# One gather of 8 KB expert rows for u and v, with repeated token rows and weights for two picks at a time

### What does this kernel compute?

```python
def block(xt):                                   # 128 tokens x 1024
    q = (xt @ w_query).reshape(T, Hh, 2, PEER_HALF)
    s = jnp.einsum('thpc,pnc->thpn', q, sub_keys)
    sv, si = lax.top_k(s, K)                     # K = 16 of 128, both halves
    ...
    eidx = jnp.take_along_axis(cidx, fi, axis=-1)
    g = jax.nn.softmax(fv, axis=-1)
    ue = expert_u[eidx]                          # rows of 1024 float32
    ve = expert_v[eidx]
    act = jax.nn.gelu(jnp.einsum('td,thkd->thk', xt, ue), approximate=False)
    return jnp.einsum('thk,thkd->td', g * act, ve)
```

### What was edited?

The host lays u and v side by side, so that one row of 8 KB holds both of an expert. One gather brings 128 such rows, 8 tokens by 16 picks, into one slot of a ring of six (three pairs of slots); it takes the place of one u gather and one v gather. Since a partition now holds token m of eight, TensorE repeats the rows of x 16 times by a matmul with a 0/1 tile (make_x), and ScalarE copies them to SBUF (copy_x), two tiles for every eight slots. The dot of a slot uses the u half. Gelu is taken for each pair of slots; two VectorE instructions for a pair write its weights into a masked tile (weigh), and TensorE adds the v halves of the pair to two of the four 32-row parts of the sum (sum_pair). GpSimd reuses the two slots after that sum. The gates are turned together with the indices (turn, copy_turned). The heads are taken in fours: pairs go round heads 0 to 3, then 4 to 7. Some small tiles move into other storage, and ScalarE loads a function table where it is needed.

```diff
-RING_U = 5
-SET = 4
-RING_V = 2 * SET
+RING = 6
+PAIRS = LAST * PH * TOPK // 2
+TILE_PAIRS = PH * TOPK // 2
...
+def of_pair(q):
+    T, j = q // TILE_PAIRS + 1, q % TILE_PAIRS
+    return T, 4 * (j // 32) + j % 4, j % 32 // 8, j % 8 // 4
...
-            def gather_u(G, k):
...
-                wait(pool, dotted, n - RING_U + 1)
...
-            def gather_v(G, k):
...
-                    wait(pool, summed_sets, n - 1)
...
+            def gather(q, e):
+                T, h, r, p = of_pair(q)
+                s = 2 * q + e
+                col = h * TOPK + 4 * (2 * p + e) + r
+                pool.indirect_dma_start(out=ring[:, s % RING, :, :].rearrange("p a d -> p (a d)"), out_offset=None,
+                                        in_=expert_uv, in_offset=bass.IndirectOffsetOnAxis(
+                                            ap=idx[T % 2][:, col:col + 1], axis=0)).then_inc(landed[s % RING], 16)
+            for q in range(PAIRS):
...
+                    pool.wait_ge(idx_ready, head_of(T, h) + 1)
+                wait(pool, summed_pairs, q - RING // 2 + 1)
+                gather(q, 0)
+                gather(q, 1)
...
+            def copy_x(v, e):
+                act.wait_ge(x_made, 2 * v + e + 1)
+                wait(act, dotted, 8 * v - 1 + e if v > 0 else 0)
+                copy(x_rep[e][:, :], x_new[:, :, :].rearrange("p a b -> p (a b)")).then_inc(x_ready, 1)
...
+            def gelu(q):
+                a = 2 * (q % 4)
+                act.wait_ge(dotted, 2 * q + 2)
+                wait(act, lw_ready, q - 3)
+                held[0] = "gelu"
+                nc.scalar.activation(glu[:, a:a + 2], dots[:, a:a + 2], ACT.Gelu).then_inc(glu_ready, 1)
...
+            def weigh(q):
+                T, h, r, p = of_pair(q)
+                dve.wait_ge(glu_ready, q + 1)
+                wait(dve, summed_pairs, q - 1)
+                for e in range(2):
+                    a, col = 2 * (q % 4) + e, h * TOPK + 4 * (2 * p + e) + r
+                    last = STT(lw[:, q % 2, e, :], place[:, 24 - 8 * r:56 - 8 * r], glu[:, a:a + 1],
+                               gate[T % 2][:, col:col + 1].broadcast_to([P, 32]), ALU.mult, ALU.mult)
+                last.then_inc(lw_ready, 1)
+            def dot(s):
+                q, e = s // 2, s % 2
+                if s % 8 < 2:
+                    dve.wait_ge(x_ready, 2 * (s // 8) + e + 1)
+                dve.wait_ge(landed[s % RING], 16 * (s // RING + 1))
+                u = ring[:, s % RING, 0, :]
+                nc.vector.tensor_tensor_reduce(u, u, x_rep[e][:, :], 1.0, 0.0, ALU.mult, ALU.add,
+                                               dots[:, 2 * (q % 4) + e:2 * (q % 4) + e + 1]).then_inc(dotted, 1)
...
+                    s = (T - 1) * SLOTS + n
+                    if 0 <= s < 2 * PAIRS:
+                        dot(s)
+                    if s % 2 == 0 and 0 <= s // 2 - 1 < PAIRS:
+                        weigh(s // 2 - 1)
...
+            def make_x(v, e):
+                T, r, p = of_visit(v)
+                c = 2 * p + e
+                pe.wait_ge(xs_ready, T)
+                wait(pe, x_ready, 2 * v + e)
+                for i in range(2):
+                    last = mm(x_new[:, i, :], repeat[32 * c:32 * c + 32, r, :],
+                              xs[32 * c:32 * c + 32, 512 * i:512 * i + 512])
+                last.then_inc(x_made, 1)
...
+            def sum_pair(q):
+                T, h, r, p = of_pair(q)
+                pe.wait_ge(lw_ready, q + 1)
...
+                for i in range(2):
+                    for e in range(2):
+                        c = 2 * p + e
+                        last = mm(acc[32 * c:32 * c + 32, i, :], lw[:, q % 2, e, :],
+                                  ring[:, (2 * q + e) % RING, 1, 512 * i:512 * i + 512],
+                                  q % TILE_PAIRS in (0, 4), h == PH - 1 and r == 3)
+                last.then_inc(summed_pairs, 1)
...
+                    v, o = j // 8 + 1, j % 8
+                    if o in (2, 7) and 0 <= v < PAIRS // 4:
+                        make_x(v, o // 7)
+                    if j % 2 == 1 and 0 <= (j - 3) // 2 < PAIRS:
+                        sum_pair((j - 3) // 2)
```

More of the change, by code:

```diff
@@ L87, in later_at, with head_of @@
     return min(5, period(M) - 1)
+def head_of(T, h):
+    return (T - 1) * PH + h
 def tile_of_head(G):
@@ L95, in slots, with heads_turned, route_begins, of_visit @@
 def slots(T):
[L97 to L107, removed]
+    return SLOTS if T <= LAST else 8
+def heads_turned(M):
+    return head_of(M - 1, 4) if M > 1 else 0
+def route_begins(T, n):
+    early, late = divmod(n - 84, 10), divmod(n - 4, 14)
+    if 0 <= early[0] < 4 and T < LAST:
+        yield head_of(T + 1, early[0]), early[1]
+    if 0 < early[0] < 5 and early[1] < 4 and T < LAST:
+        yield head_of(T + 1, early[0] - 1), early[1] + 10
+    if 0 <= late[0] < 4 and 0 < T <= LAST:
+        yield head_of(T, 4 + late[0]), late[1]
+def of_pair(q):
+    T, j = q // TILE_PAIRS + 1, q % TILE_PAIRS
+    return T, 4 * (j // 32) + j % 4, j % 32 // 8, j % 8 // 4
+def of_visit(v):
+    T, h, r, p = of_pair(4 * v)
+    return T, r, p
 class Links:
@@ L126, in program @@
 def program(nc, xT, xn_in, w_in, w_out, w_queryT, sub_t, mlstm_w, gain_cols, g_final,
-            gate_bias, expert_u, expert_v, out):
+            gate_bias, expert_uv, out):
     with ExitStack() as ctx:
@@ L151, in program @@
         top = 0
-        for name, n in (("ring_u", RING_U * D), ("ring_v", RING_V * D), ("arena", 3080), ("keys", MIX),
+        for name, n in (("ring", RING * 2 * D), ("arena", 3080), ("keys", MIX),
                         ("vals", MIX), ("cso", 3 * MIX), ("vx", MH * (MD + 1))):
@@ L160, in part @@
             return work[:, a:b]
-        ring_u = part("ring_u").rearrange("p (s d) -> p s d", s=RING_U)
-        ring_v = part("ring_v").rearrange("p (s d) -> p s d", s=RING_V)
+        ring = part("ring").rearrange("p (s a d) -> p s a d", s=RING, a=2)
         arena = part("arena")
@@ L228, in program @@
         square_out = at(0, 1024)
+        square_junk = at(1536, 512).bitcast(BF16)
+        y = at(2048, 1024)
         hx = at(2048, 1024)
-        y = sb("y", [P, D])
         n2T = sb("n2T", [P, KC, P])
+        xs = sb("xs", [P, D])
+        repeat = sb("repeat", [P, 4, P])
+        x_rep = [sb(f"x_rep{i}", [P, D]) for i in range(2)]
         w_qk = sb("w_qk", [P, 2, MH, MD])
@@ L235, in program @@
         g_fin = sb("g_fin", [P, D])
-        chosen = [sb(f"chosen{i}", [P, NJ], I32) for i in range(2)]
-        idx_v = [sb(f"idx_v{i}", [P, NJ], I32) for i in range(2)]
+        idx = [sb(f"idx{i}", [P, NJ], I32) for i in range(2)]
         gate = [sb(f"gate{i}", [P, NJ]) for i in range(2)]
[L240 to L244, removed]
+        gate16 = sb("gate16", [P, TOPK])
+        gate_sum, gate_inv = sb("gate_sum", [P, 1]), sb("gate_inv", [P, 1])
+        dots, glu = sb("dots", [P, 8]), sb("glu", [P, 8])
         c_spread = sb("c_spread", [P, P])
-        lw = sb("lw", [P, P * 4])
+        g_spread = sb("g_spread", [P, P])
+        lw = sb("lw", [P, 2, 2, 32])
+        place = sb("place", [P, 56])
         in_eight = sb("in_eight", [P, 8])
@@ L361, in program @@
         act_turn = sem("act_turn")
[L363 to L369, removed]
+        landed = [sem(f"landed{i}") for i in range(RING)]
+        dotted, summed_pairs = sem("dotted"), sem("summed_pairs")
+        res_in, acc_read, squares_ready, yrs_ready, y_ready, out_stored = (
+            sem("res_in"), sem("acc_read"), sem("squares_ready"), sem("yrs_ready"), sem("y_ready"),
             sem("out_stored"))
-        lw_all = lw[:, :]
-        lw_diagonal = bass.AP(lw_all.tensor, lw_all.offset, [list(lw_all.ap[0]), [128, 4], [40, 4], [1, 8]])
-        square_junk = subT[:, :, :].bitcast(BF16).rearrange("p a b -> p (a b)")
         block = ctx.enter_context(nc.Block())
@@ L502, in load_y @@
             def load_y(T):
-                sp.wait_ge(dotted, T * NJ)
+                sp.wait_ge(n2T_done, min(T + 1, LAST))
                 sp.wait_ge(h_stored, 16 * T)
-                wait(sp, out_stored, 16 * (T - 1))
-                sp.dma_start(y[:, :], res_dram[T]).then_inc(res_in, 16)
+                sp.dma_start(y, res_dram[T]).then_inc(res_in, 16)
             def store_y(T):
                 sp.wait_ge(y_ready, T)
-                sp.dma_start(out[(T - 1) * P:T * P, :], y[:, :]).then_inc(out_stored, 16)
+                sp.dma_start(out[(T - 1) * P:T * P, :], y).then_inc(out_stored, 16)
             load_mix(0)
@@ L545, in _ @@
                 pool.memset(tile[:, :], value)
-            pool.memset(neg_blk[:, :, :], -1.0)
-            pool.memset(lw[:, :], 0.0)
+            pool.memset(neg_one[:, :], -1.0)
+            pool.memset(place[:, :], 1.0)
+            pool.memset(repeat[:, :, :], 0.0)
             pool.iota(iota_i[:, :], [[1, TOPK]], base=0, channel_multiplier=0)
@@ L591, in _ @@
[L591 to L600, removed]
```

(206 more changed lines are left out.)

188 lines of the change are left out of this document (56 added, 132 removed).

### Where does the old version spend its time?

The page is one execution under the profiler, slowest core; times in us unless marked ns, Lnnn a source line. Parts: engine busy times, 40 slices in busy tenths (PEclk is TensorE's granted clock), DMA queues, the critical chain, the costliest instruction groups (busy, mean ns, idle before and its releaser), DMA issues.

```text
span 3449.2 us, 32420 instructions
## 1 busy us (share of the span) xinstructions
PE 2123.1 (62%) x10710; PEld 1122.0 (33%) x10710; DVE 2202.3 (64%) x5450; ACT 603.3 (17%) x1238; POOL 1942.2 (56%) x2079
## 2 busy tenths in 40 slices
PE   7999956555456545664576457645774577544443
PEld 6767755322133213321342124312431244111110
DVE  2333322776677667776776677767776777667663
ACT  1010013211022102211231123111321133101000
POOL 0000000476766676667676766766666667777775
PEclk9999968677677767776787678867886688776666
DMA  5110051799999999999999999999999999999998
GB/s 197 49 49 30 31 189 37 257 402 408 409 382 409 406 407 372 406 398 409 391 404 398 409 389 408 400 409 390 377 405 407 409 383 388 400 409 407 405 401 323
DMA packets 342724, 1169.34 MB, mean 339 GB/s; under 512 B 37124, under 2 KB 51108, under 8 KB 341544
## 3 DMA queue, kind: packets, MB, share of 16 engines
q0 software_dynamic: 294912, 1073.87, 78.9%
q1 hardware_dynamic: 47656, 93.56, 7.4%
HBM read 1145.25 MB, written 22.04 MB: 338 GB/s over the span
## 4 chain that ended last, share of the span: by engine, by line
PE 31%; DMA 28%; POOL 15%; DVE 15%; issue 9%; ACT 3%; SPq 0%; POOLq 0%; DVEq 0%; ACTq 0%
PE bank L1351 19%; DMA work<-expert_u,chosen 15%; DMA work<-expert_v,idx_v 12%; POOL work L574 8%; PE acc L1351 7%; POOL work L587 7%; DVE work L1251 7%; PE xs L1351 4%; DVE work L879 1%; DVE work L887 1%; DVE cand L879 1%; ACT work L734 1%; ACT work L731 0%; DVE rest L1154 0%; ACT work L738 0%
## 5 line engine op out<-in xcount | busy, mean ns | idle before, releaser
L1251 DVE CUSTOM_DVE_ANT_0 work<-work,xs 128x1024 f32<-128x1024 f32 x1024 | 1244.0, 1220 | 619.5 <-DMA work<-expert_u,chosen 582.1
L574 POOL DMA_INDIRECT work<-expert_u,chosen x1024 | 968.4, 946 | 1018.5 <-DVE chosen L887 599.1
L1351 PE MATMUL acc<-work,lw 128*32 128x512 f32 x4096 | 771.9, 893 | 787.8 <-DMA work<-expert_v,idx_v 771.1
L587 POOL DMA_INDIRECT work<-expert_v,idx_v x1024 | 968.0, 945 | 471.5 <-issue 302.8
L1351 PEld LDWEIGHTS acc<-work,lw 128*32 128x32 f32 x4096 | 141.6, 141 | 1178.5 <-DMA work<-expert_v,idx_v 635.7
L1351 PE MATMUL bank<-weights,work 128*128 128x512 f32 x672 | 295.0, 597 | 1.3 <-issue 1.3
L1351 PE MATMUL bank<-weights,n2T 128*128 128x256 f32 x1024 | 262.8, 414 | 0.4 <-ACT idx_v L606 0.4
L1351 PEld LDWEIGHTS bank<-weights,n2T 128*128 128x128 f32 x1024 | 208.4, 210 | 120.8 <-issue 91.8
L1351 PE MATMUL bank<-work 128*128 128x64 f32 (+3 forms) x1608 | 200.5, 293 | 36.2 <-DVEq L1179 16.6
L1351 PEld LDWEIGHTS bank<-work 128*128 128x128 f32 (+1 forms) x1608 | 186.7, 201 | 80.1 <-issue 57.9
L1351 PEld LDWEIGHTS bank<-weights,work 128*128 128x128 f32 x672 | 127.3, 191 | 158.0 <-issue 157.7
(11 more groups left out here) (197 smaller groups left out, 2092.7 us busy)
## 6 DMA issues: line engine op xcount, KB each, us to landing
work<-kv_dram SPq DMA_DIRECT2D x88, 256.0 KB, 6.2
work<-expert_u,chosen POOLq DMA_INDIRECT x1024
work<-expert_v,idx_v POOLq DMA_INDIRECT x1024
weights<-w_in SPq DMA_DIRECT2D x6, 2048.0 KB, 17.4
mix_dram<-work SPq DMA_DIRECT2D x8, 1024.0 KB, 4.0
weights<-w_queryT SPq DMA_DIRECT2D x4, 2048.0 KB, 16.7
work<-xT SPq DMA_DIRECT2D x9, 512.0 KB, 6.8
kv_dram<-work SPq DMA_DIRECT2D x9, 512.0 KB, 5.8
```

The source lines that it names most:

```text
L574: pool.indirect_dma_start(out=ring_u[:, s, :], out_offset=None, in_=expert_u, in_offset=bass.IndirectOffsetOnAxis(ap=chosen[T % 2][:, h * ...
L587: pool.indirect_dma_start(out=ring_v[:, n % 2 * SET + c, :], out_offset=None, in_=expert_v, in_offset=bass.IndirectOffsetOnAxis(ap=idx_v[T ...
L1251: nc.vector.tensor_tensor_reduce(s, s, xs[:, :, :].rearrange("p a b -> p (a b)"), 1.0, 0.0, ALU.mult, ALU.add, dots[:, col:col + 1]).then_ ...
L1351: return nc.tensor.matmul(out_, lhsT, rhs, start=start, stop=stop, skip_group_check=True)
```

### What were the times without the change?

| what | value |
|---|---|
| median of 3 runs (lowest, highest) | 3455.21 us (3455.21, 3465.79) |
| profiled execution: own time, span | 3451.0 us, 3449.2 us |
| PE busy | 2123.1 us (62%) |
| DVE busy | 2202.3 us (64%) |
| ACT busy | 603.3 us (17%) |
| POOL busy | 1942.2 us (56%) |
| DMA moved, mean over the span | 1169.34 MB, 339 GB/s |
| chain that ended last | PE 31%, DMA 28%, POOL 15%, DVE 15% |

### Did it help?

Change in run time: +25.6%.

| | before | after |
|---|---|---|
| median | 3453.75 us (10 runs) | 4335.26 us (9 runs, 4327.62 to 4347.90) |
| ratio, 95% interval | | 1.2555 [1.2535, 1.2575] |
| profiled execution: own time, span | 3451.0 us, 3449.2 us | 4341.22 us, 4338.3 us |
| DMA moved, mean over the span | 1169.34 MB, 339 GB/s | 1169.56 MB, 270 GB/s |
| PE busy | 2123.1 us | 3294.8 us |

What follows compares the result with a forecast made beforehand. The prediction took the kernel to be bound by its gathers from about 630 us to the end. Stalls of 160 to 240 us, less 55 to 80 us won, made it about 110 us slower: 3560 us, range 3380 to 3770.

Steps and rivals of the forecast that it cites:

- What bounds the kernel before, and the gain to be had: From about 630 us on, gathers fill the DMA engines; 8 KB rows win 2 to 3% of 2,690 us, 55 to 80 us.
- The mechanism: In the gather ring, slots once freed by the dot alone now wait for weights and sum; stalls of 160 to 240 us.
- the loop of nearly 10 us: From a pair's second dot through sum to its next gather: nearly 10 us, against 10.4 us for two pairs' landing.
- in-order neighbours: Output projection on PE, table loads and copies on ACT, routing on DVE: 20 to 30 us of stalls per tile, eight tiles.
- a net loss of 110 us: Whole kernel: 160 to 240 us of stalls less 55 to 80 us won, about 110 us slower; chance of slower 0.62.
- landing and dot of the next slot: In the loop, weigh stands behind the next slot's landing and dot: 2.6 + 1.3 us.
- two small writes: In the loop, VectorE's two small writes before the sum: 0.3 us, an estimate.
- issue and transfer: At the loop's end, a gather's issue (1.25 us) and start and completion of a DMA (2 us, estimate).
- The sum of a pair: In the loop on TensorE, eight records in two column parts at half the overlap: about 1.9 us.
- the doubled time: TensorE's sum in the loop at the lower clock: twice about 1.9 us.
- Landing and issue: In the loop, a 1 MB slot landing every 2.6 us, an issue of 1.25 us, DMA start and completion of 2 us.
- The other side: Engines run ahead often enough that the ring absorbs delays and the queue stays full: 3390 us; chance of faster 0.32.

### Why was the prediction wrong, and what was right in it?

**The measured cause.** The kernel took 4335.26 us in place of 3453.75 because a gathered slot is reused only after the sum of its v half, a path through four in-order engines, and the ring of three pairs is too short for that path: the dots waited 1347.8 us for gathers (before 582.1) while the DMA moved only some 300 GB/s, against 400 to 410 before. With a ring of five pairs and the path unchanged, the kernel took 3651.36 us, 684 us of the 881 us back (the room came from weights of the output projection, which that kernel left out); with each slot freed by its dot (the sums read a constant tile instead), it took 3669.91 us. Matmuls of the repeated rows cut to 32 of 512 columns, on top of the ring of five pairs, brought another 87 us (3564.58 us). The last two times are of one run each. The remaining 110 us are not explained: the first dot came 20 us later and the tail after the last gather was 10 us longer; the rest is likely to lie in the dips of the slices where the mixer runs, but no run shows it.

**What bounds the kernel before, and the gain to be had: right.** I said that the gathers fill the DMA and that 8 KB rows can win only 2 to 3% of their time. With five pairs there was a stretch in which the queue was full, and 8 KB rows moved at 419 GB/s there, against 404 to 411 in most slices with 4 KB rows: 2 to 4%. The Trainium skill, page "DMA: Bandwidth & Descriptors", section "Why small descriptors are slow (HBM only)", says that each packet carries a fixed overhead on the DMA engine's internal bus. The small gain from half the packets (147,456 in place of 294,912) agrees with a small fixed cost, though no run changed the row size alone. The changed kernel never came to use this gain.

**The mechanism: right; its size: wrong by a factor of eight.** I said that slot reuse now hangs on weights and sum, that the loop of nearly 10 us would just fit into the 10.4 us in which the other two pairs land, and that in-order neighbours would cost 20 to 30 us for each tile. So I came to a net loss of 110 us (my own bounds give 80 to 185). The kernel lost 881 us, about 110 us for each tile. The step that failed is the length of the loop. One turn, which must be done while two pairs land, took 14.5 us on average over the kernel, where I had nearly 10; before the change the same two pairs took 11.0 us, and some 3.5 us more in each of 256 turns account for the 881 us.

- The addition was wrong. The terms as I listed them are the pair's second dot (1.3 us), landing and dot of the next slot (3.9), two small writes (0.3) and the sum (1.9): 7.4 us and not 6.5. With issue and transfer (1.25 + 2) they make 10.65 us and not nearly 10, so by my own terms the loop did not fit.
- The repeated rows were not priced in the loop at all. Their matmuls stand before a sum in TensorE's order and behind a copy to SBUF: 3.56 and 1.03 us in one turn from 2001 to 2036 us. Matmuls and copies are 14.2% of the chain of waits from 1000 to 3400 us (each piece of work there is the one that the next waited for), an estimated 2.1 us of a turn of 14.5 us. Cutting these matmuls to 32 of 512 columns alone took 237 us off (4098.62 us).
- I took TensorE's other matmuls (mixer, scores, output projection) as rare stalls outside the loop. They are 13.3% of that chain, by the same estimate 1.9 us of every turn.
- The sum of a pair was taken at 1.9 us. That is what it took where the granted clock was 1.00 (1.91 us); where the clock was 0.50 (the lower level, 1.2 GHz) it took 3.6 us, and over the kernel 2.65 us on average (1357.0 us for 512 sums). I had named the doubled time and left it out of the sum.
- Landing and issue were nearer: 6.1 to 6.4 us in that stretch, where my terms gave 5.9 (2.6 + 1.25 + 2). The 2 us for start and completion of a DMA were not measured by themselves.

A loop at the limit has no slack, and from then on every added microsecond is paid in each turn: I added stalls as rare incidents on top of a loop that just fits, and it did not fit.

**What I saw only later.** A pair's weights wait for the next pair's first dot; I priced this at 3.9 us, and it makes three pairs act as two. It looked like the first thing to mend. But making the weights one step earlier won only 155 us (4179.98 us), since VectorE then waited 493 us for gelu behind the mixer's steps on ScalarE. And this together with the cut matmuls won 250 us (4085.23 us), less than the sum of the 155 and 237 us that each won alone. No single term of the path is the cause; its length against the depth of the ring is.

**The other side**, a ring that absorbs the delays and ends at 3390 us, needed more than depth: even five pairs stayed 5.6% above the kernel before, with slices that dip to 295 to 350 GB/s where the mixer runs. Before, gelu and weights were done once for each head of 16 picks and one head behind, and the slices dipped only to 372 to 390 GB/s. Two reasons are left open. One is the new place of gelu, weights and sums between the mixer's steps. The other is TensorE's amount of work, since with five pairs TensorE was busy for 83% of the span (62% before the change). The 87 us won by cutting the repeated rows there fit the second, though these rows also stand before the sums in TensorE's order.

### What carries over to other kernels?

When a buffer's release is moved from the first user to the last one of a longer chain, count the pairs of buffers that one turn of the chain really frees, price every instruction that stands before the releasing one in each engine's order, at both levels of the clock that the trace shows, and compare the sum with the time in which the remaining buffers fill. If it does not fit with a margin, the loss is not the few stalls but the whole excess in every turn. A kernel that is bound by its transfers wants each slot freed by the earliest engine that can, or more slots, before larger transfers are of use.

### What did the runs show of the hardware?

- Fed without a gap, gathers of 128 rows of 8 KB moved 419 GB/s from 1600 to 1800 us with ten slots (five pairs); gathers of 4 KB rows before the change moved 404 to 411 GB/s in most slices from 1500 to 2000 us.
- One issue of a gather of 128 rows cost GpSimd 0.937 us in the median both at 8 KB a row and at 4 KB (in the mean 1.09 and 0.95 us), so an issue goes by rows rather than by bytes.
- Matmuls into two 32-column parts had no better rate for each part than four: eight records in 1.91 us, against sixteen in 1.92 us before the change, both at a granted clock of 1.00. At 0.50 the same eight took 3.63 us. Using two of four parts doubled the time for the same products.
